# Hybrid stage: the order of scores, turnings and values of eight attention units among TensorE, ScalarE and VectorE

**Trace summary.** One profiled execution on the slowest core, in us unless ns is written; L12 is line 12 of the kernel. 1 busy time (PEld: TensorE's weight loads), 2 busy tenths in 40 slices (PEclk: granted clock), 3 DMA queues, 4 the chain that ended last, 5 costly groups with the idle time before them and its releaser, 6 DMA issues.

```text
span 1809.1 us, 26693 instructions
## 1 busy us (share of the span) xinstructions
PE 1796.9 (99%) x10311; PEld 1546.0 (85%) x10311; DVE 1312.5 (73%) x1714; ACT 1052.2 (58%) x1524; POOL 237.8 (13%) x259
## 2 busy tenths in 40 slices
PE   9999999999999999999999999999999999999998
PEld 7888899788888888889987888889888888888887
DVE  7767778777766776677688677667887667797665
ACT  7555555755655565555476655555775545675443
POOL 2020122110000011003021000002101111301110
PEclk9999999999999999999999999999999999999999
DMA  9686662462765567766335456555447664645662
GB/s 336 219 296 209 172 201 98 140 221 95 253 194 180 163 222 254 228 167 220 122 135 198 140 186 210 194 172 191 149 149 225 193 198 154 230 137 183 200 190 71
DMA packets 226815, 338.96 MB, mean 187 GB/s; under 512 B 22566, under 2 KB 170176, under 8 KB 226432
## 3 DMA queue, kind: packets, MB, share of 16 engines
q1 hardware_dynamic: 219200, 308.11, 52.4%
q0 software_dynamic: 7488, 29.14, 4.9%
HBM read 336.18 MB, written 1.05 MB: 186 GB/s over the span
## 4 chain that ended last, share of the span: by engine, by line
PE 95%; DVE 3%; ACT 1%; issue 0%; DMA 0%; POOL 0%; DVEq 0%; ACTq 0%
PE ps L1809 91%; PE ps L1814 3%; DVE wlo L1195 1%; ACT whi L742 1%; DVE xn L1195 1%; DVE xs L1203 0%; ACT ahl L742 0%; DVE ahl L1195 0%; DMA region<-front 0%; ACT region L742 0%; POOL region L564 0%; DVE mlo L1195 0%; DVE region L1203 0%; ACT xn L742 0%; DVE region L1195 0%
## 5 line engine op out<-in xcount | busy, mean ns | idle before, releaser
L1195 DVE TENSOR_TENSOR wlo<-raw,whi 128x1024 fp32r<-128x1024 f32 (+2 forms) x452 | 561.1, 1241 | 172.1 <-ACT whi L742 136.6
L742 ACT ACTIVATE whi<-raw 128x1024 fp32r<-128x1024 f32 (+2 forms) x452 | 475.6, 1052 | 75.3 <-PE ps L1809 29.2
L1809 PE MATMUL ps<-ahl,whi 128*128 128x512 f32 (+1 forms) x1824 | 402.1, 355 | 0.2 <-ACT whi L742 0.2
L1809 PEld LDWEIGHTS ps<-ahl,whi 128*128 128x128 f32 x1824 | 321.0, 189 | 46.8 <-ACT whi L742 0.6
L742 ACT ACTIVATE region<-ps 128x512 f32<-128x512 f32 (+2 forms) x268 | 156.1, 582 | 270.5 <-PE ps L1809 217.9
L1809 PE MATMUL ps<-whi,ahl 128*128 128x512 f32 (+2 forms) x944 | 298.9, 385 | 1.2 <-ACT whi L742 1.2
L1809 PE MATMUL ps<-ahl,wlo 128*128 128x256 f32 x1520 | 244.5, 283 | 0.0
L1809 PEld LDWEIGHTS ps<-ahl,wlo 128*128 128x128 f32 x1520 | 214.8, 191 | 6.3
L1809 PEld LDWEIGHTS ps<-whi,ahl 128*128 128x128 f32 x944 | 174.2, 188 | 35.4 <-ACT region L742 1.6
L1195 DVE TENSOR_TENSOR mlo<-raw,mhi 128x1024 fp32r<-128x1024 f32 (+2 forms) x132 | 163.4, 1238 | 45.1 <-ACT mhi L742 35.4
L1809 PE MATMUL ps<-whi,hhi 128*128 128x512 f32 x472 | 185.7, 393 | 0.0
(11 more groups left out here) (176 smaller groups left out, 2347.5 us busy)
## 6 DMA issues: line engine op xcount, KB each, us to landing
raw<-w_ff SPq DMA_DIRECT2D x64, 1024.0 KB, 5.2
raw<-ffn_w_down SPq DMA_DIRECT2D x44, 1024.0 KB, 4.9
raw<-ffn_w_up SPq DMA_DIRECT2D x40, 1024.0 KB, 5.8
raw<-ffn_w_gate SPq DMA_DIRECT2D x39, 1024.0 KB, 5.3
raw<-w_in SPq DMA_DIRECT2D x34, 1024.0 KB, 5.3
raw<-w_out SPq DMA_DIRECT2D x16, 1024.0 KB, 4.9
raw<-xa_wk SPq DMA_DIRECT2D x8, 1024.0 KB, 5.2
raw<-xa_wv SPq DMA_DIRECT2D x8, 1024.0 KB, 5.0
```

The lines of the kernel that those rows point to most:

```text
L742: e.activation(o, i, f, **kw).then_inc(*act.did(*names))
L1195: e.tensor_tensor(o, a, b, op).then_inc(*dve.did(*names))
L1809: m = e.matmul(o, l, r, start=start, stop=stop)
```

**Timings so far.**

| what | value |
|---|---|
| time, median of 3 | 1810.63 us |
| profiled execution: its own time / span | 1810.95 us / 1809.1 us |
| granted TensorE clock, mean | 0.999 |
| PE busy | 1796.9 us (99%) |
| DVE busy | 1312.5 us (73%) |
| ACT busy | 1052.2 us (58%) |
| POOL busy | 237.8 us (13%) |
| chain that ended last | PE 95%, DVE 3%, ACT 1% |
| window 290 to 300 us | PE busy 10.00, DVE 9.23, ACT 6.64, POOL 6.41 us |

**Task.**

```python
def hybrid_mixer(h, w_in, cmp_pe, cmp_w1, cmp_w2, nsa_out_g, ret_gn_g, w_out):
    q_n, kc, vc, ks, vs, kw, vw, gates, q_r, k_r, v_r, g_r = parts    # of h @ w_in
    o_nsa = nsa_mixer(q_n, kc, vc, ks, vs, kw, vw, gates, ...)        # 8 heads of 64, 2 key groups
    o_ret = retention(q_r, k_r, v_r, g_r, ret_gn_g)                   # 4 heads of 128
    return jnp.concatenate([rms_norm(o_nsa, nsa_out_g), o_ret], axis=-1) @ w_out
# in nsa_mixer, for the selected keys (s) and for the window (w), with ALiBi slopes:
s_s = einsum(qi, ks) * scale - slopes * dist;  p_s = masked_softmax(s_s, dist >= 0);  o_s = einsum(p_s, vs)
s_w = einsum(qi, kw) * scale - slopes * dist;  p_w = masked_softmax(s_w, ...);        o_w = einsum(p_w, vw)
o = sigmoid(g0) * o_c + sigmoid(g1) * o_s + sigmoid(g2) * o_w
```

**Change tried.** The scores of units 0 and 1 are issued together, those of unit 1 into bank 2, and those of 2 and 3 before the first turning. In the three programs the loops over units are written out: on TensorE the pieces come in pairs, values and the next scores stand directly before a turning, turning back directly before one, and the last retention or output blocks stand after the last values. ScalarE and VectorE get matching orders, with some weight splits (take) after a unit's exponentials or maximum instead of before. The coefficients are kept in two buffers. The lines taken out are the loops and expressions shown above.

```diff
+        def score_head(u, i):
+            m, g, br = HUNITS[u]
+            w = 128 * (m + 1)
+            if u == 1:
+                return PS[:, 2, i * 128:(i + 1) * 128]
+            return PS[:, 4 + 2 * g + i // 2, (i % 2) * 256:(i % 2) * 256 + w]
...
-                for u, (m, g, br) in enumerate(HUNITS):
...
+                def first_columns(u):
                     q.wait_ge(*pe.at("h_turned", l, u, 0))
                     put(hPT[u % 2][:, 0:512], PS[:, 0, :], ACT.Copy, ("h_pt", l, u))
...
+                def unit_exps(u):
+                    exps("h", l, u, 128 * (HUNITS[u][0] + 1), hP, 0.125)
+                memory_piece(s, 0)
+                first_columns(0)
+                unit_exps(1)
+                take(s, "wk", 2, 0)
+                memory_piece(s, 1)
+                memory_piece(s, 2)
+                first_columns(1)
+                unit_exps(2)
+                take(s, "wk", 3, 0)
+                memory_piece(s, 3)
+                memory_piece(s, 4)
+                values(0)
+                first_columns(2)
+                unit_exps(3)
+                memory_piece(s, 5)
+                split_to(number[s, "wv", 0], halves=1)
+                for h in range(2):
+                    halves(s + 0.5, h, 1, h)
+                take(s, "wv", 0, 0)
+                memory_piece(s, 6)
+                first_columns(3)
+                unit_exps(4)
+                take(s, "wv", 1, 0)
+                memory_piece(s, 7)
+                unit_exps(5)
+                values(1)
+                first_columns(4)
+                memory_piece(s, 9)
+                first_columns(5)
+                take(s, "wv", 2, 0)
+                unit_exps(6)
+                take(s, "wv", 3, 0)
+                memory_piece(s, 11)
+                values(2)
+                first_columns(6)
+                unit_exps(7)
+                take(s, "w_out", 0, 0)
+                memory_piece(s, 13)
+                first_columns(7)
+                fin(s, l, 0)
+                take(s, "w_out", 1, 0)
+                memory_piece(s, 15)
                 values(3)
+                halves(s + 0.5, 0, 0, 0)
                 take(s, "w_out", 2, 0)
...
-                    w, b = 128 * (m + 1), 4 + 2 * (u % 2)
+                    w = 128 * (m + 1)
                     al = ALIBI[:, 0:128] if m == 0 else ALIBI[:, 128:384]
                     q.wait_ge(*pe.at("h_scores", l, u))
                     if u >= 2:
                         q.wait_ge(*pe.at("h_turned", l, u - 2, HUNITS[u - 2][0]))
                     for i in range(4):
-                        stt(hP[u % 2][:, i, 0:w], al, 8.0 * SLOPES[4 * g + i], PS[:, b + i // 2, (i % 2) * 256:(i % 2) * 256 + w],
-                            ALU.mult, ALU.add, ("h_shift", l, u, i))
+                        stt(hP[u % 2][:, i, 0:w], al, 8.0 * SLOPES[4 * g + i], score_head(u, i), ALU.mult, ALU.add,
+                            ("h_shift", l, u, i))
...
-                    tt(coefs[0][:, o:o + 4], den[:, o:o + 4], gm[:, 4 * g:4 * g + 4, 1 + br], ALU.mult)
+                    tt(coefs[u // 2 % 2][:, o:o + 4], den[:, o:o + 4], gm[:, 4 * g:4 * g + 4, 1 + br], ALU.mult)
...
-                for u, (m, g, br) in enumerate(HUNITS):
...
+                def second_columns(u):
+                    q.wait_ge(*pe.at("h_turned", l, u, 1))
+                    cp(hPT[u % 2][:, 512:1024], PS[:, 1, :], ("h_pt", l, u))
+                take(s, "g_r", 1)
+                head(1)
+                q.wait_ge(*act.at("ret_square", l))
+                red(rsum, xr[:, :, 0], ALU.add)
+                for n in range(2):
+                    h = slice(4 * n, 4 * n + 4)
+                    ts(rvar[:, h], rsum[:, h], 4.0 / 128, eq[:, n:n + 1], ALU.mult, ALU.add, *([("ret_var", l)] if n else []))
+                weight(0)
+                head(2)
+                q.wait_ge(*pool.at("ret_root", l))
+                for n in range(2):
+                    tt(xr[:, n, 1], xr[:, n, 1], bc(rsum[:, 4 * n:4 * n + 4], 128), ALU.mult, ("ret_x", l, n))
+                take(s, "wk", 2, 0)
+                weight(1)
+                head(3)
+                take(s, "wk", 3, 0)
+                weight(2)
+                head(4)
+                for h in range(2):
+                    halves(s + 0.5, h, 1, h)
+                take(s, "wv", 0, 0)
+                value(0)
+                weight(3)
+                head(5)
+                take(s, "wv", 1, 0)
+                second_columns(4)
+                weight(4)
+                head(6)
+                take(s, "wv", 2, 0)
+                value(1)
+                second_columns(5)
+                weight(5)
+                head(7)
+                take(s, "wv", 3, 0)
+                second_columns(6)
+                weight(6)
+                take(s, "w_out", 0, 0)
+                value(2)
+                second_columns(7)
+                fin_var(s, l, 0)
+                weight(7)
+                split_to(number[s, "w_out", 1], halves=1)
+                fin(s, l, 0)
+                take(s, "w_out", 1, 0)
+                halves(s + 0.5, 0, 0, 0)
                 value(3)
...
-                        if u >= 2:
+                        if u == 3:
+                            q.wait_ge(*dve.at("ret_centred", l))
+                        elif u >= 2:
                             q.wait_ge(*dve.at("h_shift", l, u - 2, 3))
-                        elif u == 1:
-                            q.wait_ge(*dve.at("ret_centred", l))
                     for i in range(4):
                         for u in units:
                             m, g, br = HUNITS[u]
-                            w, b = 128 * (m + 1), 4 + 2 * g
-                            mm(PS[:, b + i // 2, (i % 2) * 256:(i % 2) * 256 + w], qT[g * 64:g * 64 + 64, i, m * 128:(m + 1) * 128],
+                            w = 128 * (m + 1)
+                            mm(score_head(u, i), qT[g * 64:g * 64 + 64, i, m * 128:(m + 1) * 128],
                                kvv[g * 64:g * 64 + 64, 2 * br, 0:w], True, True, *([("h_scores", l, u)] if i == 3 else []))
                 q.wait_ge(*dve.at("ret_scores", l))
                 q.wait_ge(*dve.at("keys", l))
-                scores(0)
+                scores(0, 1)
...
-                for u, (m, g, br) in enumerate(HUNITS):
...
+                def turn_unit(u):
+                    m = HUNITS[u][0]
                     q.wait_ge(*act.at("h_exp", l, u, 3))
...
                     for k in range(m + 1):
...
                         if k == 0 and u:
                             q.wait_ge(*act.at("h_pt", l, u - 1))
                         if k == 1 and u > 4:
                             q.wait_ge(*dve.at("h_pt", l, u - 1))
...
                         if u == 4 and k == 1:
                             q.wait_ge(*act.at("memory", l, 7))
                         for i in range(4):
...
+                            turned(PS[:, k, i * 128:(i + 1) * 128], hP[u % 2][:, i, k * 128:(k + 1) * 128], 128,
                                    *([("h_turned", l, u, k)] if i == 3 else []))
...
+                memory_piece(s, 0)
+                scores(2, 3)
+                q.wait_ge(*dve.at("g_r", l, 0))
+                turn_unit(0)
+                memory_piece(s, 1)
+                memory_piece(s, 2)
+                turn_unit(1)
+                memory_piece(s, 3)
+                memory_piece(s, 4)
+                values(0)
+                scores(4, 5)
+                turn_unit(2)
+                memory_piece(s, 5)
+                q.wait_ge(*act.at("h_pt", l, 2))
+                q.wait_ge(*dve.at("ret_x", l, 1))
+                blocks(s + 0.5, 0, 1, 0)
+                q.wait_ge(*act.at("memory", l, 5))
+                blocks(s + 0.5, 1, 1, 1)
+                memory_piece(s, 6)
+                turn_back(0)
+                q.wait_ge(*dve.at("a", s + 0.5, 0, 1))
+                turn_unit(3)
+                memory_piece(s, 7)
+                memory_piece(s, 8)
+                values(1)
+                scores(6, 7)
+                turn_unit(4)
+                memory_piece(s, 9)
+                turn_back(1)
+                turn_unit(5)
+                memory_piece(s, 10)
+                memory_piece(s, 11)
+                values(2)
+                turn_unit(6)
+                memory_piece(s, 12)
+                memory_piece(s, 13)
+                turn_back(2)
+                turn_unit(7)
+                memory_piece(s, 14)
+                memory_piece(s, 15)
+                values(3)
+                q.wait_ge(*dve.at("fin", l, 0))
+                q.wait_ge(*act.at("h_pt", l, 7))
+                blocks(s + 0.5, 0, 0, 0)
```

More of the change, by code:

```diff
@@ L997, in values @@
                     put(OT, PS[:, 2, :], ACT.Copy, ("h_values", l, j))
-                for u, (m, g, br) in enumerate(HUNITS):
-                    if u in (2, 4, 6):
-                        values(u // 2 - 1)
-                    memory_piece(s, 2 * u)
```

(16 more changed lines are left out.)

**Forecast.** TensorE was taken as the bound, VectorE close behind. New waits would take back the whole 3.4 us saving and end each layer's stage 1.0 to 1.4 us later: 1810.6 + 2 x 1.1 = 1812.8 us, range 1808.0 to 1817.0.

**After the run.** The kernel needs nearly the same time, 0.42% more.

The changed kernel takes 1818.33 us (median of 6 runs, 1817.89 to 1818.89) against 1810.67 us for the kernel before (median of 6): 7.66 us more, a ratio of 1.0042 with a 95% interval from 1.0031 to 1.0052. It is slower by more than 0.2%. The profiled execution took 1818.89 us, at the top of the six, with a span of 1817.1 us.

A forecast was written before the change was run, and what follows sets the result against it.

The forecast's parts named there:

- Unit 1's scores, 1.1 us a layer, cost nothing more when paired: On TensorE, unit 1's lone scores (1.16 us) should cost nothing more when paired with unit 0's, saving 1.1 us a layer.
- The strongest other case: Copies and splits come in time, TensorE keeps the saved 1.7 us of each layer: 1807.2 us; faster by over 0.2%: chance 0.14.
- The saving itself: On TensorE, each layer: 1.1 us from paired scores, 0.6 us from fewer islands of small matmuls; 3.4 us over two layers.
- The first two waits: TensorE: piece 3 waits for ScalarE's copy of piece 1 until 299.7 us, piece 4 for VectorE's wk 2 split until about 303.2.
- units and pieces keep a lag of about 1.1 us: After piece 4, following the new orders by the same durations, units and pieces stay about 1.1 us late.
- 0.3 us for all later waits: Values and the next weight splits after piece 4 may add 0.3 us; the stage ends 1.0 to 1.4 us later.
- VectorE is full behind it and gives nothing back: Behind the stage's delay of 1.0 to 1.4 us, VectorE is full, so none of the delay is recovered.

**Why the kernel became slower, and where the prediction was wrong.**

**The main cause.** In the changed order both halves of the split of the weights wk 2 come too late for TensorE. ScalarE splits (2.15 us) ahead of copying out piece 1, so piece 3 waited 2.06 us in each layer. VectorE splits behind another unit's shift and maximum and two products, so in the first layer piece 4 waited 0.73 us more. In the second layer TensorE's granted clock fell to 0.50 after the first wait; the slow piece 3 swallowed the second wait and cost 0.5 us beyond it. With that split alone put back to its old place on both engines, and TensorE's new order kept, the kernel took 1813.3 us instead of 1818.3, with the clock at 1.00 in both layers: 5.0 of the 7.7 us. The other way round, the old kernel with only this split moved late took 1812.9 us instead of 1810.7. Both halves count: with piece 1's copy ahead of ScalarE's split, and VectorE's half left late, the wait moved to piece 4 and the time rose to 1820.5 us. VectorE's half alone was not put back.

The same move costs 5.0 us in the new order and 2.2 us in the old. In the old order piece 3 waited 1.08 us and piece 4 not at all, because TensorE still had unit 1's scores (1.1 us) and the first values (1.0 us) to do before piece 4; the clock stayed at 1.00. This is read from the traces; no run took the two jobs away one by one.

**The rest, 2.6 us, is no single wait.** After that repair TensorE still waited in each layer for unit 3's shift (1.1 us), two weight splits (0.9 us) and VectorE's copy of turned columns (0.2 us), in the second layer also for ScalarE's copy of piece 5 (0.3 us), less what it saved in small matmuls. Taking one of these waits away moved it: with the shift earlier the time was 1812.7 us and 0.89 us of waiting stood at the next turning of retention blocks; with the split of wv 3 earlier it was 1813.4 us, and 0.3 and 0.6 us stood at unit 7's turning and the last block. TensorE's new order asks for the unit chain and for the weights earlier than VectorE and ScalarE supply both. That this holds for all of the 2.6 us is argued from these two removals; no run took all the waits away together.

**"Unit 1's scores, 1.1 us a layer, cost nothing more when paired": true, and worth nothing.** In the changed kernel 40 small matmuls took 4.04 us where 32 had taken 4.03. But with this part alone the time was 1810.4 us, within the noise of 1810.7. The prediction began with TensorE as the bound because it was busy for all of 10 us. It was also held to the pace of VectorE, which stood at 9.23 us beside it. The saved microsecond came back as 0.3 us of waiting for unit 1's exponentials and 0.76 us for ScalarE's copy of the first values; ScalarE was late with it because it had waited 1.22 us for VectorE. The strongest other case, 1807.2 us, rested on the same reading. The saving itself, 1.7 us a layer by the prediction, was about right: in the changed kernel's first layer TensorE's waits by start times add up to about 5.1 us, and the stage (from the end of piece 0 to w_out) became 3.4 us longer. That 1.7 us is an estimate, the difference of the two.

**The first two waits: forecast well.** The prediction put piece 3 at 299.7 and piece 4 at 303.2 us. In the first layer they began at 300.28 and 304.15 in an execution that was 0.66 us late at piece 0, so 299.6 and 303.5 on the old scale.

**The step that failed: "units and pieces keep a lag of about 1.1 us", with 0.3 us for all later waits.** The lag was read from the start of the same piece. When piece 4 began 1.2 us late, the new order still had the first values to do (1.0 us), which the old one had done: by work done TensorE was 2.2 us behind. Then came waits for the same two engines that were only lumped together: by start times 0.4 us at piece 9, 0.3 at the third values and 0.9 at piece 13, 1.6 us instead of 0.3. That makes 3.8 us; by difference, fewer changes between small matmuls and pieces gave back 0.4, and the stage became 3.4 us longer in the first layer. In the second layer the clock (0.5 us) and the copy of piece 5 (0.3 us) made it 4.1 us; the prediction had no term for either. Forecast was 1.0 to 1.4 us, and 1812.8 us instead of the measured 1818.3, which lies outside its range. The direction was right, but this term was three times too small, and the prediction gave only 0.25 to a loss of over 0.2%.

**"VectorE is full behind it and gives nothing back": half right.** Nothing was given back: the 7.5 us lost in the two stages are found again in the total. But VectorE is full only in the first half of the stage. With the split put back it was idle for 1.3 us at 330 us and for 2.2 us at 348 us, both times waiting for ScalarE's part of a weight split, and a wait of TensorE that was taken away in that half still came back.

**What to carry to other kernels.**

When two in-order engines are both near full, as here at 10.00 and 9.23 of 10 us, work that one of them saves can be worth nothing until the other's chain is shorter too; test the saving alone before building an order around it. Count a lag by the work done, not by the start of one block, since a new order also changes what lies between blocks. Small jobs between the blocks of the busiest engine are slack for its suppliers, and taking them away makes the suppliers late. Put a supplier's work into its idle time ahead of a wait, not behind the wait: ScalarE's 2.15 us of splitting had 3.1 us of idle time just ahead of the exponentials. Where a stage runs twice, look at both times: the second lost 0.7 us more than the first, by a lower clock and a wait that the first does not have.

**What the runs showed of the hardware.**

A wait of 2.06 us left TensorE's granted clock at 1.00 in the first layer of the changed kernel. In the second layer the same wait, of the same length, was followed by 0.50 (the 1.2 GHz level), from 0.9 us after piece 3 had begun and for about 3 us of full work. With the copy of piece 1 moved ahead of the split, a wait of 2.97 us was followed by 0.50 from the first matmul of piece 4 on, in both layers, again for about 3 us. At this level 24 matmuls of 256 columns took 4.30 to 4.35 us instead of 2.85. In the four kernels whose waits in the two stages were at most 1.1 us, and in the old kernel with the scores paired (0.76 us), the clock stayed at 1.00 there. Why the wait of 2.06 us did both, no run shows. The Trainium skill, "TensorE: Matmul & The Clock Gate", Part 1, says that the clock is gated to half rate after the engine has idled and returns after it has been kept busy; the trace with the copy moved ahead agrees, with 0.50 in the windows after the wait and 1.00 again from 307 us in the first layer.
